# NSA block compression: blocks as the stationary operand, weights read from where the load put them, the gates' product moved behind

### What is the reference?

```python
def _compress(t, pe, w1, w2):
    c = t.reshape(B, n_chunks, CMP_STRIDE, G, dk)
    blk = jnp.concatenate([c[:, j:j + n_cmp] for j in range(r)], axis=2)
    blk = (blk + pe[:, None, :]).transpose(0, 1, 3, 2, 4).reshape(B, n_cmp, G, CMP_BLOCK * dk)
    return jax.nn.gelu(blk @ w1) @ w2       # w1: 2048 x 256, w2: 256 x 64
...
q, kc, vc, ks, vs, kw, vw, gl = jnp.split(h @ w_in, cuts, axis=-1)
gates = jax.nn.sigmoid(gl).reshape(B, S, G, Hg, 3)
k_cmp = _compress(kv(kc), pe_k, ck_w1, ck_w2)
v_cmp = _compress(kv(vc), pe_v, cv_w1, cv_w2)
```

### Which lines change?

The blocks (128 x 124) become the stationary operand and 256 columns of `w1` the moving one, so that a compression is 16 fp32 matmuls of 256 columns where it was 32 of 124. The sums lie with the 124 blocks on the partitions, in banks 6 and 7; ScalarE's GELU writes them to `q_st`, TensorE transposes them (two transposes for each compression) and ScalarE copies them to `hid`. The first compression reads its weights in the ring itself. The second one's panels are loaded by DMA straight into `w_hi32`, and ScalarE's copies are gone; `cmp_used` only signals that a slot was read. The gates' product moves behind both compressions, with the second pair of transposes in its middle, and the gates' transposes move behind the second layers.

```diff
--- before.py
+++ after.py
@@ -72,7 +72,7 @@
 
 
 PHASES = [
-    ("cmp_kv", 1, 4), ("nsa_v", 1, 4), ("nsa_g", 0, 2), ("cmp_w1", 2, 2), ("cmp_w2", 0, 2),
+    ("cmp_kv", 1, 4), ("nsa_v", 1, 4), ("cmp_w1", 2, 2), ("nsa_g", 0, 2), ("cmp_w2", 0, 2),
     ("nsa_k", 1, 4), ("nsa_q", 2, 4), ("nsa_out", 2, 4), ("mem_k", 2, 4),
     ("mem_v", 2, 2), ("ca_q", 2, 4), ("ca_out", 2, 4),
     ("ffn_up_a", 6, 4), ("ffn_down_a", 4, 2), ("ffn_up_b", 5, 4), ("ffn_down_b", 4, 2),
@@ -258,6 +258,7 @@
 
         gates = view("gates", [P, NT * 48], side)
         hid = view("hid", [P, 2 * 2 * CMPW], side, NT * 48)
+        cmp_hidden = lambda i: q_st[0:CMPW, 2 * P * i:2 * P * (i + 1)]
         kcmp = view("kcmp", [P, CMPW], side, NT * 48 + 4 * CMPW)
         probs, probs_r = (view("probs", [P, 4 * S], x) for x in (spare, spare_r))
         probs_t, probs_tr = (view("probs_t", [P, 4 * S], x, 4 * S) for x in (spare, spare_r))
@@ -505,7 +506,7 @@
             "k_hi", "k_lo", "v_hi", "q_hi", "q_lo", "scores", "negmax", "probs", "coef", "scaled", "turned", "hi", "lo",
             "summed", "o_hi", "o_lo")}
         ns = {n: sem("nsa_" + n) for n in (
-            "kv_hi", "kv_lo", "low_zero", "gates_turned", "gates_in", "zero", "gates", "scores", "negmax", "probs", "coef", "scaled", "turned", "hi", "lo", "summed", "corr",
+            "kv_hi", "kv_lo", "low_zero", "gates_turned", "hidden", "hidden_turned", "gates_in", "zero", "gates", "scores", "negmax", "probs", "coef", "scaled", "turned", "hi", "lo", "summed", "corr",
             "o", "o_hi", "o_lo")}
         mem_squared = sem("mem_squared")
         mem_inverted, mem_spread, mem_ready = sem("mem_inverted"), sem("mem_spread"), sem("mem_ready")
@@ -565,7 +566,17 @@
                         sp.wait_ge(lo_done[j], 2 * r)
                         load(r, j)
 
-            loads(1, PAIR0["merge_b"])
+            r1 = PAIR0["cmp_w1"] + 1
+            loads(1, r1)
+            for j in range(2):
+                sp.wait_ge(*((slot0_free, 1), (tile_done, TILE0["nsa_v"] + NT))[j])
+                sp.wait_ge(w_full[j], 16 * r1)
+                sp.dma_start(w_hi32[:, j * PANEL:(j + 1) * PANEL], a["panels"][2 * r1 + j]).then_inc(w_full[j], 16)
+            for j in range(2):
+                sp.wait_ge(lo_done[j], 2 * r1)
+                sp.wait_ge(w_full[j], 16 * r1 + 16)
+                load(r1 + 1, j)
+            loads(r1 + 2, PAIR0["merge_b"])
             for n in range(10):
                 r, j = PAIR0["merge_b"] + n // 2, n % 2
                 sp.wait_ge(lo_done[j], 2 * r)
@@ -744,35 +755,42 @@
                     last = mm3(bank(6 + t), w(PANEL + (t * KD + k) * P), hk(k), k == 0, k == KD - 1)
                 last.then_inc(tile_done, 1)
             product_tokens("nsa_v", 1, htok, 4, free=TILE0["cmp_kv"] // 2 + 1)
+            r0 = PAIR0["cmp_w1"]
+            for i, weights in enumerate((ring, w_hi32)):
+                pe.wait_ge(blocks, 16 * i + 16)
+                for j in range(2):
+                    pe.wait_ge(w_full[j], 16 * (r0 + i) + 16)
+                    for k in range(8):
+                        w0 = j * PANEL + k * 2 * P
+                        last = mm(psum[0:CMPW, 6 + i, 0:2 * P],
+                                  cols(big, i * (4 * S) + 24 * S + (8 * j + k) * CMPW, CMPW), weights[:, w0:w0 + 2 * P],
+                                  j == 0 and k == 0, j == 1 and k == 7)
+                    if j == 0:
+                        last.then_inc(slot0_free, 1)
+                last.then_inc(tile_done, 2)
+
+            def cmp_turn(i):
+
+
+                pe.wait_ge(ns["hidden"], i + 1)
+                for k in range(2):
+                    last = nc.tensor.transpose(psum[:, 4 + i, k * CMPW:(k + 1) * CMPW], cmp_hidden(i)[:, k * P:(k + 1) * P],
+                                               ident[0:CMPW, 0:CMPW])
+                last.then_inc(ns["hidden_turned"], 1)
+
+            for b in range(2):
+                pe.wait_ge(evac[b], half("cmp_w1", 0, 0))
+            cmp_turn(0)
             pe.wait_ge(small_split, 4)
-
             for k in range(KD):
+                if k == KD // 2:
+                    cmp_turn(1)
                 last = mm3(psum[0:48, 2, :], (wg_hi[:, k * 48:(k + 1) * 48], wg_lo[:, k * 48:(k + 1) * 48]), hk(k),
                            k == 0, k == KD - 1)
             last.then_inc(tile_done, 2)
-            for i in range(2):
-                pe.wait_ge(blocks, 16 * i + 16)
-                for b in range(2):
-                    pe.wait_ge(evac[b], half("cmp_w1", i, 0) - (i == 0))
-                for j in range(2):
-                    weights_here("cmp_w1", i, j)
-                    for t in range(2):
-                        for k in range(8):
-                            w0 = j * PANEL + k * 2 * P + t * P
-                            last = mm(bank(t, CMPW), w_hi32[:, w0:w0 + P],
-                                      cols(big, i * (4 * S) + 24 * S + (8 * j + k) * CMPW, CMPW),
-                                      j == 0 and k == 0, j == 1 and k == 7)
-                        if j == 1:
-                            last.then_inc(tile_done, 1)
-                    if j == 0:
-                        last.then_inc(slot0_free, 1)
+            pe.wait_ge(small_in, 64)
             for b in range(2):
-                pe.wait_ge(evac[b], half("cmp_w2", 0, 0))
-            for t in range(NT):
-                last = nc.tensor.transpose(psum[:, 3, t * 48:(t + 1) * 48], gate_rows[:, t * P:(t + 1) * P],
-                                           ident[0:48, 0:48])
-            last.then_inc(ns["gates_turned"], 1)
-            pe.wait_ge(small_in, 64)
+                pe.wait_ge(evac[b], half("nsa_g", 0, 0))
             for k in range(2):
                 last = mm(bank(0, CMPW), w2_k[:, k * P:(k + 1) * P], hid[:, k * CMPW:(k + 1) * CMPW], k == 0, k == 1)
             last.then_inc(tile_done, 1)
@@ -782,6 +800,12 @@
                     last = mm(psum[0:NCMP, 1, g * HD:(g + 1) * HD], hid[:, h0:h0 + NCMP],
                               w2_v[:, k * HD:(k + 1) * HD], k == 0, k == 1)
             last.then_inc(tile_done, 1)
+            for b in range(2):
+                pe.wait_ge(evac[b], half("cmp_w2", 0, 0))
+            for t in range(NT):
+                last = nc.tensor.transpose(psum[:, 3, t * 48:(t + 1) * 48], gate_rows[:, t * P:(t + 1) * P],
+                                           ident[0:48, 0:48])
+            last.then_inc(ns["gates_turned"], 1)
 
             product("nsa_k", 1, hk)
 
@@ -1428,16 +1452,36 @@
                     nc.scalar.activation(nsa_values(k, 0), bank(TOKEN_BANK[k]).rearrange("p (x d) -> p x d", d=HD),
                                          ACT.Copy, scale=r_tok[:, k:k + 1]).then_inc(ns["kv_hi"], 1)
 
-            phase("nsa_v", 1, value_hi, tokens=0, whole=True)
-
-            for i in range(2):
-                act.wait_ge(slot0_free, 2 + i)
-                hi(PAIR0["cmp_w1"] + 1 + i, 0, whole=i == 0)
-                for k in range(2):
-                    wait_tile("cmp_w1", i, k)
-                    h0 = (2 * i + k) * CMPW
-                    nc.scalar.activation(hid[:, h0:h0 + CMPW], bank(k, CMPW), ACT.Gelu_apprx_tanh).then_inc(evac[k], 1)
-                hi(PAIR0["cmp_w1"] + 1 + i, 1, whole=i == 0)
+            value_hi(0, 1)
+
+            def cmp_used(i, j):
+
+
+                at_ = 3 + 2 * i + j
+                nc.scalar.copy(start[:, at_:at_ + 1], eps[:, 0:1]).then_inc(hi_done[j], 2)
+
+            def cmp_gelu(i):
+                act.wait_ge(tile_done, TILE0["cmp_w1"] + 2 * i + 2)
+                nc.scalar.activation(cmp_hidden(i), psum[0:CMPW, 6 + i, 0:2 * P], ACT.Gelu_apprx_tanh) \
+                    .then_inc(ns["hidden"], 1)
+
+            def cmp_rows(i):
+                act.wait_ge(ns["hidden_turned"], i + 1)
+                nc.scalar.copy(hid[:, 2 * i * CMPW:(2 * i + 2) * CMPW], psum[:, 4 + i, 0:2 * CMPW]).then_inc(evac[i], 2)
+
+            act.wait_ge(slot0_free, 2)
+            cmp_used(0, 0)
+            act.wait_ge(tile_done, TILE0["cmp_w1"] + 2)
+            cmp_used(0, 1)
+            cmp_gelu(0)
+            for j in range(2):
+                act.wait_ge(w_full[j], 16 * (PAIR0["cmp_w1"] + 2))
+                cmp_used(1, j)
+            cmp_gelu(1)
+            cmp_rows(0)
+            hi(PAIR0["nsa_k"], 0)
+            cmp_rows(1)
+            hi(PAIR0["nsa_k"], 1)
             wait_tile("cmp_w2", 0, 0)
             nc.scalar.copy(kcmp[:, :], bank(0, CMPW)).then_inc(evac[0], 1)
             wait_tile("cmp_w2", 0, 1)
```

### What does the profiler show before the change?

How to read it: one execution, slowest core, us unless ns; L and a number is a source line. 1 busy time by engine, 2 the same in 40 slices (tenths; PEclk the granted TensorE clock), 3 DMA queues, 4 the chain that set the end, 5 groups by cost and what they waited for, 6 DMA issues and landing times.

```text
span 1861.0 us, 24378 instructions
## 1 busy us (share of the span) xinstructions
PE 1809.7 (97%) x8928; PEld 1501.3 (81%) x8928; DVE 935.8 (50%) x1308; ACT 774.0 (42%) x1396; POOL 890.2 (48%) x675
## 2 busy tenths in 40 slices
PE   6999999999999999999999999999999999999997
PEld 5887878788888888888867888888788888888886
DVE  6357998625568822885751221238665320022436
ACT  4456887543432322224443332359224431233233
POOL 4244777484444444444432454448544344444442
PEclk9999999999999999999999999999999999999998
DMA  4421000252123233224221023220232223222321
GB/s 170 136 91 46 1 1 24 91 182 91 46 91 113 90 113 120 106 90 158 91 69 67 24 90 107 96 68 1 88 106 91 91 90 113 90 91 91 113 90 46
DMA packets 24270, 161.52 MB, mean 87 GB/s; under 512 B 2944, under 2 KB 3456, under 8 KB 5376
## 3 DMA queue, kind: packets, MB, share of 16 engines
q1 hardware_dynamic: 23184, 158.35, 24.6%
q10 hardware_dynamic: 1008, 2.12, 0.4%
HBM read 158.36 MB, written 2.10 MB: 86 GB/s over the span
## 4 chain that ended last, share of the span: by engine, by line
PE 93%; DVE 3%; ACT 2%; issue 1%; DMA 0%; POOL 0%; DVEq 0%; SPq 0%; ACTq 0%
PE psum L587 90%; PE psum L825 2%; DVE acc L1988 1%; PE psum L1143 1%; DMA xt<-in_x 0%; DVE h_lo L2097 0%; DVE big L2555 0%; POOL w_lo L2594 0%; ACT q_st L1717 0%; PE psum L1046 0%; ACT spare_r L1727 0%; DVE o_acc L2125 0%; DVE h_lo L1982 0%; ACT tmp L1717 0%; ACT sqt L1734 0%
## 5 line engine op out<-in xcount | busy, mean ns | idle before, releaser
L2594 POOL TENSOR_TENSOR w_lo<-ring,w_hi_r 128x1024 fp32r<-128x1024 f32 (+2 forms) x268 | 640.0, 2410 | 754.2 <-ACT w_hi_r L1243 748.2
L587 PE MATMUL psum<-h_hi,w_hi_r 128*128 128x512 f32 x1200 | 470.9, 392 | 11.4 <-DVE h_lo L1982 10.0
L587 PE MATMUL psum<-big_r,w_hi_r 128*128 128x512 f32 (+1 forms) x1568 | 467.2, 381 | 3.9 <-DVE xt L1882 1.9
L587 PE MATMUL psum<-h_lo,w_hi_r 128*128 128x512 f32 x1200 | 468.6, 390 | 0.0
L587 PE MATMUL psum<-h_hi,w_lo 128*128 128x512 f32 x1200 | 468.4, 390 | 0.0
L1243 ACT CAST w_hi_r<-ring 128x1024 fp32r<-128x1024 f32 x286 | 283.9, 1042 | 369.0 <-PE psum L587 360.9
L587 PEld LDWEIGHTS psum<-big_r,w_hi_r 128*128 128x128 f32 x1568 | 289.8, 188 | 61.4 <-issue 4.4
L587 PE MATMUL psum<-big_r,w_lo 128*128 128x512 f32 (+1 forms) x784 | 298.3, 380 | 0.0
L587 PEld LDWEIGHTS psum<-h_hi,w_hi_r 128*128 128x128 f32 x1200 | 226.3, 189 | 59.7 <-issue 12.7
L587 PEld LDWEIGHTS psum<-h_hi,w_lo 128*128 128x128 f32 x1200 | 226.3, 189 | 47.7
L587 PEld LDWEIGHTS psum<-h_lo,w_hi_r 128*128 128x128 f32 x1200 | 226.3, 189 | 46.5
(11 more groups left out here) (349 smaller groups left out, 2514.1 us busy)
## 6 DMA issues: line engine op xcount, KB each, us to landing
ring<-in_panels SPq DMA_DIRECT2D x146, 1024.0 KB, 4.9
xt<-in_x SPq DMA_DIRECT2D x4, 512.0 KB, 8.8
out<-big SPq DMA_DIRECT2D x8, 256.0 KB, 2.2
ring<-in_panels SPq DMA_DIRECT2D x2, 512.0 KB, 7.0
big<-in_mem ACTq DMA_DIRECT2D x1, 1024.0 KB, 5.0
q_st<-in_ple ACTq DMA_DIRECT2D x1, 512.0 KB, 3.4
spare<-in_w_gate ACTq DMA_DIRECT2D x1, 192.0 KB, 7.0
spare<-in_w_k ACTq DMA_DIRECT2D x1, 128.0 KB, 9.4
```

The costliest lines, as they stand in the source:

```text
L587: return nc.tensor.matmul(o, l, r, start=start, stop=stop, **kw)
L2594: g.tensor_tensor(w_lo[:, p], ring[:, p], plain(w_hi[:, p]), ALU.subtract) \
```

### What were the times without the change?

| | before |
| --- | --- |
| median of 3 runs | 1861.7 us (1860.75 to 1862.03) |
| profiled execution | 1862.83 us, span 1861.0 us |
| TensorE matmul (PE) busy | 1809.7 us (97%) |
| TensorE weight load (PEld) busy | 1501.3 us (81%) |
| VectorE (DVE) busy | 935.8 us (50%) |
| ScalarE (ACT) busy | 774.0 us (42%) |
| GpSimd (POOL) busy | 890.2 us (48%) |
| chain that ended last | PE 93%, DVE 3%, ACT 2%, issue 1% |
| HBM read / written | 158.36 MB / 2.10 MB |

### What was expected?

The prediction took TensorE to bound the kernel; compressions -0.2, waits -1.0 and new transposes +0.5 summed to -0.7 us. It predicted 1861.2 us, range 1859.3 to 1863.5.

### What happened to the run time?

Change in run time: -0.17%.

| | before | after |
| --- | --- | --- |
| median | 1860.8 us (1858.79 to 1862.69, 14 runs) | 1858.02 us (1855.23 to 1860.77, 14 runs) |
| ratio after / before | | 0.9983, 95% interval 0.9975 to 0.9992 |
| span of the profiled execution | 1861.0 us | 1856.4 us |
| TensorE matmul busy | 1809.7 us | 1806.7 us |
| ScalarE busy | 774.0 us | 766.9 us |

A forecast was written before the change was run, and what follows sets the result against it.

The forecast's parts named there:

- a sum of -0.7 us: Whole change: compressions -0.2, waits -1.0, new transposes +0.5 us; within 0.2% given 0.90.
- TensorE bounds the kernel, ScalarE's copies are worth nothing by themselves: In this stretch TensorE idles only about 1.0 of 23.3 us; taking four weight copies off ScalarE is mostly worth nothing.
- the first term: Both compressions: 64 matmuls of 256 columns at 0.226 us take 14.5 us where they took 14.7, -0.2 us.
- The other price that I named: Compressions priced at 0.255 us a record, from a 256-column pair elsewhere: 16.3 us, and the sum +1.1 us.
- half of that pair's record, 0.34 us: Compressions, strongest way to slower: 64 passes at 0.34 us take 21.8 us, kernel about 1868 us; slower given 0.06.
- the second term: TensorE's two waits around the compressions go, through separate banks and GELUs under other matmuls: -1.0 us.
- The four new transposes cost 0.5 us: TensorE's transposes of the compressions' results: about 0.5 us added, an estimate.

### Why was the prediction wrong?

The forecast was no measurable change, 1861.2 us within 1859.3 to 1863.5, from a sum of -0.7 us. (From the 1861.7 us of the kernel before that sum gives 1861.0; nothing stands for the other 0.2.) The kernel became faster, 1858.02 us against 1860.8, ratio 0.9983 (0.9975 to 0.9992). The terms of the sum had the right signs; two of them were sized too small, the compressions' own time and the waits (-1.90 us together where the forecast had -1.2).

**Main cause.** From the first matmul behind the value product to the first of the key product TensorE needs 21.70 us instead of 23.26, and the lead is not lost behind it: 2.31 us at the key product, it was 4.7 us at 1264 us. With seven idle matmuls (1.6 us) put in front of the compressions the ratio to the kernel before was 0.9997 (0.9988 to 1.0006), and the profiled span 1861.0 us, the same as before. So the 1.6 us of TensorE's time in this stretch are what the change is shown to bring. The measured difference was 2.8 us in the medians, and when the kernel was timed again 3.5 us in the medians and 1.9 us by the ratio (0.999, 0.9981 to 0.9999). What is over 1.6 us is not told apart from the clock, whose lower stretches fall differently from one execution to the next; single runs of the unchanged kernel before lay 3.9 us apart (1858.79 to 1862.69). Two variants with nearly the same short stretch did not show the gain in the whole: with each wide matmul split in two the stretch was 21.84 us and the ratio 0.9998 (0.9988 to 1.0008), and with ScalarE's copies put back 21.97 us and 1.0001 (0.9992 to 1.0011). Both intervals still hold what the stretch would give, 0.9992 and 0.9993.

**Where the 1.6 us come from.** The gates' product now stands behind the compressions and covers the second GELU, its transposes and ScalarE's casts of the next weights. With the product put back in front the stretch grew to 26.30 us (ratio 1.0017, 1.0007 to 1.0026), with waits of 0.26 and 2.40 us and a mean clock of 0.57 of full speed in the 4 us behind, which alone cost about 1.6 us. Taking the two old waits out of the kernel before, with banks of their own and another order of small steps, brought nothing: stretch 23.65 us, since the key product then waited 1.85 us for a copy behind ScalarE's casts. So it is the order that turns the freed waits into time. In both of those runs the new wait was for a small copy of ScalarE behind a cast of 2 us; whether moving that copy in front of the cast would do as well was not tried. The new orientation adds less. With the waits out, the compressions took 14.29 us with weights stationary and 13.81 us with blocks stationary: 0.48 us. In all: -1.42 us from the waits, -0.48 from the compressions' matmuls, +0.46 from the new transposes and -0.12 from the small steps behind them give -1.56 us.

**Step by step.**
- "TensorE bounds the kernel, ScalarE's copies are worth nothing by themselves": right in the main. With ScalarE's copies put back into the kernel after, the stretch was 21.97 us, 0.27 us more, and no wait showed. The whole, at a ratio of 1.0001 (0.9992 to 1.0011), neither confirms nor refutes it.
- "A 256-column fp32 record costs as much as an fp32r one of 512, 0.226 us, so the compressions take 14.5 us where they took 14.7, -0.2 us": the first term mis-sized, it measured -0.48 us. A record takes (7.07 - 0.38) / 31 = 0.216 us, and the compressions 13.81 us, 0.7 us less than forecast. The 14.7 us of before were too high as well, since they counted whole records that overlap: without waits it was 14.29 us. The other price that I named, 0.255 us from a pair followed by one-column matmuls, was further off, and half of that pair's record, 0.34 us, was further off still: a record of 256 columns lasted 0.379 us while the next one started after 0.216.
- "The waits are worth 1.0 us": the second term mis-sized. The recorded idle time was 1.03 us, but with the waits gone the compressions took 14.29 instead of 15.71 us, 1.42 us less. The idle time begins only where the last matmul's record ends, and a record of 0.275 us is longer than the 0.112 us to the next start. This overlap of 0.16 us is lost at every wait too; by an estimate from these numbers that makes 1.03 + 2 x 0.16 = 1.35 of the 1.42 us.
- "The four new transposes cost 0.5 us": right in size, though no number stood behind that estimate. The gates' product with them in it took 0.46 us more.
- Together the sum should have been -1.6 us, not -0.7. That alone doesn't put the time under the range: 1861.7 - 1.6 = 1860.1 us lies inside it. The sum also stood on a median of three runs, 1861.7 us, while later medians of the same kernel were 1860.8 to 1861.8 us, and it had no term for the clock, which leaves single runs 3.9 us apart. The last 1.2 us under 1860.8 - 1.6 = 1859.2 us stay open between the clock and something that no run here separates from it.

**The size of a record.** With the blocks stationary, records of 256 columns start 0.216 us apart and records of 128 columns 0.109 us apart. The Trainium skill (TensorE: Matmul & The Clock Gate, section "Wait — 56ns, not 53.3ns?") gives start-to-start times of N ÷ 2.4 GHz plus about 2.5 ns for a warm array. An estimate by that rule, if each fp32 column of a record counts as two, is 215.8 ns for 256 columns and 109.2 ns for 128, and with that reading the traces agree. The 512-column fp32r matmuls of this kernel, from which I took my price, start 0.227 us apart. That is 11 ns more than the same rule gives for 512 columns, and here the measurement decides.

### What carries over to other kernels?

Price a matmul by the distance between starts of the same type and operand layout, and price a wait by the gap between starts on its two sides, not by the idle time alone. In this kernel a wait of TensorE was worth something only when the work moved over it also covered the next wait in line; here a product of 5.5 us that nobody needed yet was that work. For gains of one part in a thousand compare one stretch of two traces, and check the whole with a padded copy of the faster kernel, since the total also carries where the clock's lower stretches fell.

### What did the runs show of the hardware?

- fp32 records with the 124 blocks stationary start 0.109 us apart at 128 moving columns and 0.216 us at 256, so width costs next to nothing: 13.97 and 13.81 us for the same work in both compressions. With 128 weight columns stationary and 124 moving the distance is (14.45 - 0.275) / 127 = 0.112 us, more than for 128 moving columns in the other layout. Why is not shown.
- With the gates' product back in front, a TensorE wait of 2.40 us was followed by 1.2 GHz, the lower of the two levels: mean clock 0.57 over 4 us, and sixteen matmuls took 1.92 us where they took 1.08 in the kernel after.
- Which parts of a program run at the lower level is not fixed by the program. In two traces of the kernel after the mean clock from 27 to 30 us was 0.81 and 0.77, and it was 1.00 in the kernel before and in the one with seven idle matmuls added, all ahead of the changed code. From 20 to 60 us it was 0.91 in the kernel after and 0.96 in the one with ScalarE's copies put back, with nearly the same instructions, and the latter was 2.8 us ahead at the stretch. The Trainium skill (TensorE: Matmul & The Clock Gate, section "What's actually happening") says that the clock gate's window is free-running and "doesn't reset when your kernel starts"; these traces agree as far as they show the changes of level at shifted places; how large the shift can be they do not show.
